# Attention's choice of keys spread over its units, and RG-LRU's r and input tiles partly in other memory

## What was changed

In attention the scores become a list of their own that runs a row block ahead of the choice, with two score buffers in turn: four steps in each of the first two units, then two, then one per unit. The choice takes no step in units 0 and 1, six in each of units 2 to 6, two in unit 7, and then four per unit up to unit 23. VectorE takes up a convolution tile one unit later than before; TensorE and ScalarE keep theirs. The threshold uses the score buffer in place of a scratch buffer.

In RG-LRU every second pair of heads has its r and input tiles in the place where the last norm's weights lay. The sigmoids of a pair then wait for the pair two before, and the wait for the pair just before moves to the tanh, since the other two tiles are still shared by all pairs. The copy of the last norm's weights moves behind the last round's start.

```diff
--- before.py
+++ after.py
@@ -778,7 +778,16 @@
         room = Room(work, kvT_at)
         bias = room.take(P, H, T)
         keep_buf = [room.take(P, T) for _ in range(2)]
-        score, sel_a, sel_b = (room.take(P, T) for _ in range(3))
+
+        score_buf, sel_a = [room.take(P, T) for _ in range(2)], room.take(P, T)
+
+        def score_steps(u):
+
+            return 4 if u < 2 else 2 if u < 4 else 1 if u < 2 * H else 0
+
+        def choice_steps(u):
+
+            return 0 if u < 2 else 6 if u < H - 1 else 2 if u < H else 4 if u < 3 * H else 0
         best = room.take(P, 8)
         count = room.take(P, 2)
         logit_buf = [room.take(P, T) for _ in range(3)]
@@ -810,12 +819,10 @@
                 w, arrived = chunk("conv", tile // 2)
                 yield from dense_steps(pe, w, arrived, tile % 2, h_tile, 2)
 
-        def pe_choose_steps(pe, t):
-            if t == 0 or t == TT:
-                return
-            width = (t + 1) * P
-            for h in range(H):
-                i = (t - 1) * H + h
+        def pe_score_steps(pe):
+            for i in range((TT - 1) * H):
+                t, h = 1 + i // H, i % H
+                width = (t + 1) * P
                 if i == 0:
                     pe.wait_ge(S["ki"], 2)
                 if i >= 2:
@@ -861,24 +868,25 @@
             pe.wait_ge(S["bias_d"], 4)
             pe.wait_ge(S["bias_a"], 4)
             pe_query_key(pe, 0)
+            scores = pe_score_steps(pe)
             for u in range(len(units) + 2):
                 if u + 1 < len(units):
                     pe_query_key(pe, u + 1)
                 if u >= 2:
                     pe_values(pe, u - 2)
-                upto(convolution, 1 + u % 2)
-                if u < len(units):
-                    t, h = units[u]
-                    if h == 0:
-                        choosing = pe_choose_steps(pe, t + 1)
-                    upto(choosing, 4)
+                upto(convolution, conv_steps(u))
+                upto(scores, score_steps(u))
                 if 0 <= u - 1 < len(units):
                     pe_turn_probs(pe, u - 1)
             upto(convolution)
 
+        def conv_steps(u):
+
+            return 2 if u % 2 else 1
+
         def conv_done(u):
 
-            return min(CT, (8 + sum(1 + v % 2 for v in range(u + 1))) // 4)
+            return min(CT, (8 + sum(conv_steps(v) for v in range(u + 1))) // 4)
 
         def act_pad(act, tile):
             act.wait_ge(S["dense"], DENSE["conv"] + tile + 1)
@@ -889,12 +897,9 @@
             act.activation(padded[tile % 2][:, 3:], psum[6 + (DENSE["conv"] + tile) % 2][:, :], ACT.Copy, scale=1.0
                            ).then_inc(S["pad"], 1)
 
-        def act_choose_steps(act, t):
-            if t == 0 or t == TT:
-                return
-            width = (t + 1) * P
-            for h in range(H):
-                i = (t - 1) * H + h
+        def act_score_steps(act):
+            for i in range((TT - 1) * H):
+                width = (2 + i // H) * P
                 act.wait_ge(S["score"], i + 1)
                 if i >= 2:
                     act.wait_ge(S["score_done"], i - 1)
@@ -916,7 +921,7 @@
             for h in range(1, H, 2):
                 act.wait_ge(S["flip"], h + 1)
                 act.activation(bias[:, h, :], psum[h % 5][:, :], ACT.Copy, scale=1.0).then_inc(S["bias_a"], 1)
-            padded_tiles = 2
+            padded_tiles, scores = 2, act_score_steps(act)
             for u in range(len(units) + 2):
                 if u >= 2 and units[u - 2][1] == H - 1:
                     t = units[u - 2][0]
@@ -932,9 +937,7 @@
                     lw, st = logit_buf[u % 3][:, 0:width], stats[:, u, :]
                     act.wait_ge(S["neg_max"], u + 1)
                     act.activation(lw, lw, ACT.Exp, bias=st[:, 0:1], accum_out=st[:, 1:2]).then_inc(S["exp"], 1)
-                    if h == 0:
-                        choosing = act_choose_steps(act, t + 1)
-                    upto(choosing, 4)
+                    upto(scores, score_steps(u))
                 if 0 <= u - 1 < len(units):
                     act_turned_probs(act, u - 1)
 
@@ -966,20 +969,12 @@
 
         kept_at = {}
 
-        def dve_choose_steps(dve, t):
-            if t == TT:
-                return
-            width = (t + 1) * P
-            keep, causal = keep_buf[t % 2][:, 0:width], C("causal", P, T - width, width)
-            if t == 0:
-                dve.tensor_copy(keep, causal).then_inc(*dstep.up())
-                kept_at[0] = dstep.n
-                return
-            sc, cap_a, cap_b = (v[:, 0:width] for v in (score, sel_a, sel_b))
-            for h in range(H):
-                i = (t - 1) * H + h
+        def dve_score_steps(dve):
+            for i in range((TT - 1) * H):
+                t, h = 1 + i // H, i % H
+                width = (t + 1) * P
                 dve.wait_ge(S["relu"], i + 1)
-                rv, w = sq[:, i % 2, 0:width], wi_dt[:, t, h:h + 1]
+                sc, rv, w = score_buf[t % 2][:, 0:width], sq[:, i % 2, 0:width], wi_dt[:, t, h:h + 1]
                 if h == 0:
                     dve.tensor_scalar(sc, rv, w, None, ALU.mult).then_inc(S["score_done"], 1)
                 else:
@@ -987,21 +982,32 @@
                     dve.scalar_tensor_tensor(out=sc, in0=rv, scalar=w, in1=sc, op0=ALU.mult, op1=ALU.add
                                              ).then_inc(S["score_done"], 1)
                 yield
-            dve.wait_ge(S["score_done"], t * H)
-            dve.tensor_tensor(sc, sc, causal, ALU.add).then_inc(*dstep.up())
-            cur = sc
-            for r in range(TOPK // 8):
-                dve.wait_ge(*dstep.now())
-                dve.max(best, cur).then_inc(*dstep.up())
+
+        def dve_keep_causal(dve):
+            dve.tensor_copy(keep_buf[0][:, 0:P], C("causal", P, T - P, P)).then_inc(*dstep.up())
+            kept_at[0] = dstep.n
+
+        def dve_choose_steps(dve):
+            for t in range(1, TT):
+                width = (t + 1) * P
+                keep, causal = keep_buf[t % 2][:, 0:width], C("causal", P, T - width, width)
+                sc, cap_a = score_buf[t % 2][:, 0:width], sel_a[:, 0:width]
+                dve.wait_ge(S["score_done"], t * H)
+                dve.tensor_tensor(sc, sc, causal, ALU.add).then_inc(*dstep.up())
+                cur = sc
+                for r in range(TOPK // 8):
+                    dve.wait_ge(*dstep.now())
+                    dve.max(best, cur).then_inc(*dstep.up())
+                    yield
+                    if r < TOPK // 8 - 1:
+                        dve.wait_ge(*dstep.now())
+                        dve.match_replace(cap_a, best, cur, -3.0e38).then_inc(*dstep.up())
+                        cur = cap_a
+                        yield
+                dve_threshold(dve, sc, TOPK, best[:, 7:8], cap_a, sc, keep, count)
+                dve.tensor_scalar(keep, keep, 1.0, -NEG, ALU.subtract, ALU.mult).then_inc(*dstep.up())
+                kept_at[t] = dstep.n
                 yield
-                if r < TOPK // 8 - 1:
-                    dve.wait_ge(*dstep.now())
-                    dve.match_replace(cap_a, best, cur, -3.0e38).then_inc(*dstep.up())
-                    cur = cap_a
-                    yield
-            dve_threshold(dve, sc, TOPK, best[:, 7:8], cap_a, cap_b, keep, count)
-            dve.tensor_scalar(keep, keep, 1.0, -NEG, ALU.subtract, ALU.mult).then_inc(*dstep.up())
-            kept_at[t] = dstep.n
 
         def dve_exponents(dve, u):
             t, h = units[u]
@@ -1030,7 +1036,7 @@
             for pv in padded:
                 dve.memset(pv[:, 0:3], 0.0).then_inc(*dstep.up())
             dve.wait_ge(S["bias_out"], 16)
-            upto(dve_choose_steps(dve, 0))
+            dve_keep_causal(dve)
             dve.wait_ge(*dstep.now())
             for tile in range(2):
                 dve_convolve(dve, tile)
@@ -1039,23 +1045,18 @@
                 dve.tensor_copy(bias[:, h, :], psum[h % 5][:, :]).then_inc(S["bias_d"], 1)
             dve.wait_ge(S["bias_d"], 4)
             dve.wait_ge(S["bias_a"], 4)
-            convolved = 2
+            convolved, scores, choosing = 2, dve_score_steps(dve), dve_choose_steps(dve)
             for u in range(len(units) + 2):
                 if u < len(units):
-                    t, h = units[u]
-                    if h == 0:
-                        if t:
-                            upto(choosing)
-                        choosing = dve_choose_steps(dve, t + 1)
                     dve_exponents(dve, u)
-                    upto(choosing, 1 if h < 2 else 3)
                 if 0 <= u - 1 < len(units):
                     dve_probs(dve, u - 1)
-                while convolved < conv_done(u):
+                upto(choosing, choice_steps(u) // 2)
+                while convolved < conv_done(u - 1):
                     dve_convolve(dve, convolved)
                     convolved += 1
-                if u < len(units):
```

(15 more changed lines are left out.)

## The program it belongs to

```python
def _dsa_attention(q, k, v, q_idx, w_idx, k_idx, rel_bias):
    ...
    topk = min(TOPK_MAX, L // 4)          # 128 of up to 512 keys
    ...
        dots = jnp.einsum('bqhd,bsd->bqhs', qib, k_idx)
        score = jnp.einsum('bqh,bqhs->bqs', wib, jax.nn.relu(dots)).astype(jnp.float32)
        causal = key_pos[None, :] <= t[:, None]
        score = jnp.where(causal[None], score, -jnp.inf)
        _, sel = lax.top_k(score, topk)
    ...

def rglru_mixer(h, w_in, conv_w, conv_b, gate_a_w, gate_a_b, gate_x_w, gate_x_b, lam, w_out):
    xb, g = jnp.split(h @ w_in, 2, axis=-1)
    ...
    r = jax.nn.sigmoid(jnp.einsum('bshi,hij->bshj', xh, gate_a_w).reshape(B, S, B_WIDTH) + gate_a_b)
    i = jax.nn.sigmoid(jnp.einsum('bshi,hij->bshj', xh, gate_x_w).reshape(B, S, B_WIDTH) + gate_x_b)
    log_a = -RG_C * r.astype(jnp.float32) * jax.nn.softplus(-lam.astype(jnp.float32))
    a = jnp.exp(log_a)
    mult = jnp.sqrt(-jnp.expm1(2.0 * log_a))
    bterm = mult * (i * xc).astype(jnp.float32)
    _, hseq = lax.associative_scan(_linear_combine, (a, bterm), axis=1)
    y = hseq.astype(h.dtype) * jax.nn.silu(g)
    return y @ w_out
```

## The kernel as it stood

| what | value |
|---|---|
| time, median of 3 runs | 2704.57 us (2701.99 to 2705.44) |
| profiled execution | 2702.58 us, span 2700.6 us |
| TensorE matmul busy | 2514.6 us (93%) |
| VectorE busy | 1829.0 us (68%) |
| ScalarE busy | 1378.7 us (51%) |
| attention's units | about 195 to 395 us of the span |
| RG-LRU's rounds | about 2440 to 2620 us of the span |

### One profiled run, no edit

One profiled execution on the slowest core, in us unless ns is written; L12 is line 12 of the kernel. 1 busy time (PEld: TensorE's weight loads), 2 busy tenths in 40 slices (PEclk: granted clock), 3 DMA queues, 4 the chain that ended last, 5 costly groups with the idle time before them and its releaser, 6 DMA issues.

```text
span 2700.6 us, 29219 instructions
## 1 busy us (share of the span) xinstructions
PE 2514.6 (93%) x10970; PEld 1861.8 (69%) x10970; DVE 1829.0 (68%) x2580; ACT 1378.7 (51%) x1896; POOL 108.5 (4%) x52
## 2 busy tenths in 40 slices
PE   5998788988969999999999999999989999998889
PEld 3443344566856777777777777777769978776667
DVE  5347863566547888888888888888873366526663
ACT  3432223343335667676666677666655442325672
POOL 0000000000002000000000000000240000000000
PEclk8989888998988999999999999999989999999999
DMA  7310020154446999999999999999982332331210
GB/s 247 94 63 1 0 63 16 32 187 153 161 131 253 368 375 368 375 370 372 367 376 369 375 367 375 367 373 374 413 333 80 108 110 80 92 101 63 78 63 32
DMA packets 197124, 575.44 MB, mean 213 GB/s; under 512 B 14792, under 2 KB 114248, under 8 KB 161712
## 3 DMA queue, kind: packets, MB, share of 16 engines
q1 hardware_dynamic: 176720, 516.55, 52.9%
q10 hardware_dynamic: 13344, 31.77, 3.1%
q0 software_dynamic: 6912, 25.17, 2.4%
HBM read 552.99 MB, written 20.47 MB: 212 GB/s over the span
## 4 chain that ended last, share of the span: by engine, by line
PE 83%; DVE 9%; ACT 3%; DMA 2%; issue 2%; ACTq 0%; DVEq 0%
PE bank L139 19%; PE bank L1879 12%; PE bank L1884 12%; PE bank L1881 12%; PE bank L472 7%; PE bank L1906 4%; PE bank L147 3%; PE bank L2947 2%; PE bank L1398 2%; PE bank L1399 2%; PE bank L1400 2%; PE bank L1892 1%; PE bank L432 1%; PE bank L1159 1%; DVE work L999 1%
## 5 line engine op out<-in xcount | busy, mean ns | idle before, releaser
L1997 DVE TENSOR_TENSOR rounded_ring<-ring,rounded 128x1024 fp32r<-128x1024 f32 x448 | 524.1, 1218 | 12.3 <-ACT rounded L1991 8.1
L1879 PE MATMUL bank<-rounded 128*128 128x512 f32 x1408 | 458.3, 407 | 2.9 <-ACT rounded L1991 2.9
L1991 ACT ACTIVATE rounded<-ring 128x1024 fp32r<-128x1024 f32 x448 | 438.9, 1061 | 3.0 <-DMA ring<-in_w_dn 2.4
L1881 PE MATMUL bank<-rounded 128*128 128x512 f32 x1408 | 435.8, 391 | 0.0
L1879 PEld LDWEIGHTS bank<-rounded 128*128 128x128 f32 x1408 | 258.3, 189 | 76.5 <-issue 19.6
L1881 PEld LDWEIGHTS bank<-rounded 128*128 128x128 f32 x1408 | 265.2, 188 | 57.3
L1997 DVE TENSOR_TENSOR rounded_end<-work,rounded 128x1024 fp32r<-128x1024 f32 x256 | 296.0, 1217 | 2.6 <-ACT rounded L1991 2.6
L1884 PE MATMUL bank<-rounded_ring,rounded 128*128 128x512 f32 x896 | 278.1, 392 | 5.3 <-DVE rounded_ring L1997 5.3
L1991 ACT ACTIVATE rounded<-work 128x1024 fp32r<-128x1024 f32 x256 | 250.0, 1057 | 5.1 <-DMA work<-in_w_dn 5.1
L139 PE MATMUL bank<-h_hi,w_hi 128*128 128x512 f32 x512 | 209.6, 409 | 15.2 <-DVE h_lo L2679 9.8
L2644 DVE TENSOR_TENSOR w_lo<-ring,w_hi 128x1024 fp32r<-128x1024 f32 x100 | 117.9, 1220 | 144.5 <-ACT w_hi L2635 144.4
(11 more groups left out here) (411 smaller groups left out, 3980.6 us busy)
## 6 DMA issues: line engine op xcount, KB each, us to landing
ring<-in_w_gu SPq DMA_DIRECT2D x192, 1024.0 KB, 7.1
work<-in_w_gu SPq DMA_DIRECT2D x64, 1024.0 KB, 6.5
work<-in_w_dn SPq DMA_DIRECT2D x64, 1024.0 KB, 6.8
ring<-in_w_dn SPq DMA_DIRECT2D x64, 1024.0 KB, 7.3
ring<-in_a_w_in SPq DMA_DIRECT2D x24, 1024.0 KB, 5.2
ring<-in_w_in SPq DMA_DIRECT2D x20, 1024.0 KB, 5.4
work<-in_w_ada SPq DMA_DIRECT2D x18, 1024.0 KB, 5.0
expert_rows<-work ACTq DMA_DIRECT2D x31, 512.0 KB, 8.0
```

Of the source, the lines that this page charges most:

```text
L1879: pe.matmul(bank[:, :], lo, w_hi[:, n * 512:(n + 1) * 512], start=first, stop=False)
L1881: pe.matmul(bank[:, :], hi, w_hi[:, n * 512:(n + 1) * 512], start=False, stop=False)
L1991: act.activation(e_w_hi[h % E_HALVES], w, ACT.Copy).then_inc(S["e_hi"], 1)
L1997: dve.tensor_tensor(w_lo, w, e_w_hi[h % E_HALVES].bitcast(F32), ALU.subtract).then_inc(S["e_lo"], 1)
```

## Expected

The prediction took engines waiting for each other, none full, to bound both stretches. From 2704.6 us it took 15 us for attention and 9.8 us for RG-LRU, giving about 2680 us, range 2665 to 2694 us.

## Measured

Change in run time: -1.5%.

The kernel after takes 2663.96 us (median of 4 runs, 2662.88 to 2665.1) against 2704.59 us for the kernel before on the same chip: a ratio of 0.985, 95% interval 0.983 to 0.987. The profiled execution has a span of 2661.9 us against 2700.6 us, 38.7 us less, and the trace places them so: attention's stage (first logits to last probabilities on VectorE) 22.7 us shorter, RG-LRU's six rounds (first to last gate sigmoid on ScalarE) 16.6 us shorter, start and end 0.8 and 1.0 us; some 2.3 us are given back between the two stages, in code that was not changed.

A forecast was written before the change was run, and what follows sets the result against it.

The forecast's parts named there:

- Neither engine is full in these stages: Around attention, over 230 us, VectorE is busy for 162.5 us and TensorE for 184.5 us; engines wait for each other.
- About half of 31.5 us of waits, 15 us, reaches the end: Attention: of VectorE's waits for padded tiles (16.8 us) and relus (10.3 + 4.4 us), about 15 us come off the time.
- the discount: Attention: only about half of 31.5 us counts, since TensorE has some 45 us of slack and some score waits stay.
- The later convolution removes the wait: Attention: taking up a convolution one unit after its tile was padded removes nearly all of VectorE's 16.8 us wait.
- Spread choice and early scores: Attention: one score per unit, not four in a row, eases relu waits (10.3 + 4.4 us) beyond the first row block.
- RG-LRU's rounds lose their 9.8 us of waits: RG-LRU: with more tiles in turn, gate sigmoids no longer wait for the pair before; all 9.8 us count.
- The copy of the last norm's weights costs nothing: End of RG-LRU's loop: the moved copy falls where VectorE waits 6.9 us anyway, so it adds no time.
- The way to a slower kernel: Attention: spread choice delays maxima, ScalarE's 55.3 us of waits grow by a third, 2713 us; slower by over 0.2%: chance 0.04.

## Review

### Why the prediction was wrong

It forecast 2680 us, faster by 24.6 us, and the kernel became faster by 40.6 us. The direction was right. Both terms of its sum were too small, by about as much each: 15 us for attention, which gave 23.6 us, and 9.8 us for RG-LRU, which gave 17.1 us (with RG-LRU's part put back alone the kernel took 2681.0 us).

The main cause of the outcome is idle time that went. In attention VectorE stood still in the middle of a unit for what TensorE makes in that same unit; its idle time fell from 46.0 to 25.1 us and the stage became 22.7 us shorter. In RG-LRU a wait at the head of the gates went, and with it the slow gate products behind it; the six rounds became 16.6 us shorter.

- **Neither engine is full in these stages: right.** VectorE was busy for 153.7 of attention's 199.7 us before and for 151.9 of 177.0 us after. It was idle time that went, not work.
- **About half of 31.5 us of waits, 15 us, reaches the end: the step that failed for attention.** VectorE's waits for padded convolution tiles (16.8 us) went wholly and those for relus, which its score sums need, fell from 14.7 to 9.1 us. That is 22.4 us, and it reached the end nearly whole: 22.7 us of the stage, 23.6 us of the time. The reason for the discount was that TensorE has only some 45 us of slack. It did not bind: TensorE's busy time fell too, from 161.0 to 156.1 us, at a granted clock (its share of full speed) of 0.93 instead of 0.89. Busy time of an engine that is kept waiting was no floor for a stage in which it waited less.
- **The later convolution removes the wait: right, but not by itself.** With this as the only change the kernel before took 2699.7 us (ratio 0.9989, 0.9977 to 1.0001) and its stage 199.4 us, since VectorE then waited for relus instead (27.8 instead of 14.7 us). With the convolution taken up in the same unit as its padding again, and all else as after, the kernel took 2675.8 us and the stage was 16.2 us longer. So these waits could not be priced one by one: TensorE's convolution products stood ahead of both, of the tile that is padded and of the score that the relu takes.
- **What the prediction did not see: VectorE's order in a unit.** After the change the probabilities and the convolution come first, and the score sums, which need what TensorE makes in that same unit, come behind them. With the sums put ahead of the probabilities and all else as after, the kernel took 2708.3 us, attention 223.4 us, and VectorE waited 54.5 us for relus. The order and the later convolution are both needed for attention's gain.
- **Spread choice and early scores: less than the prediction credited them with, in sum.** With the choice bunched and the scores asked for late, but with this order and the later convolution, the kernel took 2669.4 us and attention 181.7 us. So these two give some 5 us in sum. This is a net: 15.7 us less in the second and third of the four row blocks, where the whole change has nearly all its gain (20.8 of 22.7 us), and 11.0 us more in the first and last.
- **Order and later convolution are needed, not sufficient.** Both put into the kernel before gave 2698.0 us, with a stage of 194.1 us. Between that and 181.7 us lie differences that were not run apart: four scores a unit instead of three, at most six steps of choice instead of seven, half of them ahead of the convolution. The traces put the difference into the last two row blocks (64.3 and 35.0 us against 60.2 and 27.1 us), where TensorE ran at a granted clock of 0.85 and 0.82 against 0.91 and 1.00; which of the three does it stays open.
- **RG-LRU's rounds lose their 9.8 us of waits: the mechanism right, the term too small.** The waits of ScalarE for the pair of heads before went, and a round takes 26.48 us instead of 30.56 us, 4.1 us where the wait was 2.46 us. The other 1.6 us are TensorE's own, and the sum had no term for them: it stood idle for 3.4 us because of the wait, and the gate products after that ran at a granted clock of 0.69 and took 3.67 us instead of 1.98 us. With products that are thrown away put into that idle time, and the wait kept, the kernel before fell to 2697.3 us (ratio 0.9973, 0.9963 to 0.9983) and its rounds by 6.6 us in all. With the 9.8 us that makes 16.4 of the 16.6 us. The Trainium skill bears on this in "TensorE: Matmul & The Clock Gate", in the part on the HAM clock gate: TensorE is throttled to 1.2 GHz by default and it is activity that releases it to 2.4 GHz. This trace agrees, with 0.69 of full speed on average behind the idle time and 1.00 without it. The loss is not certain, though: in 2 of 20 such rounds, over five traces, the products took 1.98 us behind the same idle time.
- **The copy of the last norm's weights costs nothing: right.** From the last gate sigmoid to the first of the output's products it was 8.8 us and is 7.7 us.
- **The way to a slower kernel, that ScalarE waits longer for each maximum, came true in part and cost nothing:** the wait grew from 55.3 to 61.4 us while the stage became shorter. ScalarE was busy for 49 of 177 us, and its longer wait did not lengthen the stage.

### What to carry to other kernels

In a software pipeline of engines that each execute a list in order, put what needs another engine's work of the same step at the end of the step's list, and what others are waiting for at its head; then look at all waits that hang on one engine together, since removing one alone may only move it, as it did here. When TensorE stands behind a wait, add to the wait what the products after it lose if the clock falls: read the same instruction's duration and the granted clock behind the wait and in a stretch without one, in several rounds, since the loss can be missing in some.

### What the runs showed of the hardware that was not expected

TensorE with four more products in each of four rounds (3.6 us a round) finished earlier than without them: 7.3 us less over the kernel, since the two gate products that follow took 1.98 us instead of 3.67 us. And in attention the length of the stage and the granted clock go together: 0.83 in the longest (223.4 us), 0.89 before (199.7 us), 0.93 after (177.0 us), with the same products in all three, and TensorE's busy time went from 179.9 to 161.0 to 156.1 us. Which of the two drives the other there, no run shows.
